# Sixteen own-token projections run between the steps of the state-space stage, with memory laid out anew

## The chip, the cores and the metric

The program runs on the 8 cores of one Trainium2 chip. Each core makes its own 256 tokens of one prompt of 2048 tokens and the 16 tokens of one sampled stream, 272 own tokens in all; cores exchange nothing. The metric is the device time in us of the slowest core. In the profile PE is TensorE (matmuls), PEld its weight loads, DVE is VectorE, ACT is ScalarE, POOL is GpSimd, SP is the queue that issues most DMAs.

## The reference

One layer has two branches over one input projection, and an output projection with a norm behind them:

```
z_s, xbc, dtr, q, k, v, z_a, qi, ki, wi = split(x @ w_in)
# state-space branch
xbc = silu(causal_conv4(xbc));  xs, B, C = split(xbc);  dt = softplus(dtr + dt_bias)
y = ssd_scan(xs, dt, -exp(a_log), B, C, state) + d_skip * xs
y_ssd = rms_norm_by_group(y * silu(z_s)) * norm_w
# attention branch: the 256 best keys of each query by an indexer, then softmax with a distance bias
score = sum_h wi_h * relu(qi_h . ki);  keys = top_k(score, 256)
att = softmax(q . k[keys] / sqrt(128) - slope * distance) @ v[keys] * silu(z_a)
# out
y = layer_norm(alpha * x + concat(y_ssd, att) @ w_out) * g + b
```

d_model is 1024, x has 1024 columns (16 heads of 64), B and C 2 x 128 each, q and z_a 8 heads of 128, k and v 2 heads of 128. K, V, ki, B and x are needed of all earlier tokens, so every core projects them for the whole prompt up to its own end; q, z_a, z_s, C and qi are needed of the core's own tokens alone.

## The kernel before

Every float32 matmul operand is kept as a rounded high part and the rest, a low part, and a product is three matmuls (`PARTS`): high by high, low by high, high by low. A projection block is 128 columns of `w_in`; a group is one block by one cut of tokens. Cuts are 512, 512, 512, 256 (`PRE_CUTS`, earlier tokens) and 272 (`OWN_CUT`, own tokens). A group is 8 k-tiles by 3 parts, 24 matmuls (L624), into one of four PSUM banks. A block's weights are loaded by SP (L546) into one of three slots (`NSW`), cast to the high part by ScalarE (L719) or GpSimd (L941), and the low part is subtracted by GpSimd (L943) in two halves over the raw weights.

Four stages run one after another, with a join of all engines between them.

`stage_project` makes all projections in an order written by `plan_projections` (L142). First the indexer's keys and queries and K; VectorE then chooses keys, 33 rounds of counting on VectorE (L1069 to L1083) with one count of each on ScalarE (L876, `sum_up`), then ties (L1156 to L1166). Meanwhile TensorE makes the second K block, V, and the raw blocks of `SPILL` (L135): B0, B1 and x7, whose chunks are stored to DRAM because their convolution must wait for VectorE. Between the chunks stand own-token groups, 10 by `OWN_EARLY` and 2 by `OWN_FIRST`, taken from the list q, za, zs of 24 blocks (L165). ScalarE stores the three masks ahead of the groups in `MASK_BEFORE` (L434) and so waits there for the choice to end. Then come x0 to x6, chunk by chunk, with the other own groups one after each chunk and one reloaded chunk of `SPILL` after each (15 in all). Of each chunk ScalarE writes a raw slot (three, `NRAW`), VectorE convolves (L1012, three of L1015), ScalarE applies SiLU (L918), TensorE turns it into rows two chunks later (L677), VectorE weighs it (L1224), and TensorE adds its state product four chunks later (L692). q is scaled and za and zs pass SiLU on ScalarE; all three are stored to DRAM (`q_sp`, `za_sp`, `zs_sp`).

`stage_ssd` (L1278) runs over three tiles: 128 own tokens, the 16 sampled ones, 128 own tokens. Of a tile n TensorE does `head` (turns x and B, sums), `sums(n, 0)`, `turn_y(n - 1)`, `sums(n, 1)`, `with_state`, `within`, `to_state`; VectorE, ScalarE and GpSimd answer in between. Ahead of a tile's `head` stands a wait for `y_done` of the tile before (VectorE L1692). After the tiles come the sampled tokens' attention (logits L1487, turning of the probabilities L1495, values L1510) and the mean squares (L1502), whose logarithm and exponential on ScalarE (L1570, L1572) end the stage. The same stage loads q, K, V, masks and distances from DRAM, splits them into parts (L1544, L1599, L1523, L1628, L1527, L1709, L1615) and makes the score bias on GpSimd (L1612).

`stage_attend` does the prompt's attention, `stage_out` the output projection and the norm.

## Time and profile before

| what | us |
|---|---|
| device time, median of 3 runs | 887.8 (885.07 to 889.52) |
| device time of the profiled run | 883.17 |
| its span, slowest core | 881.0 |
| its spans, all cores | 869.7 to 881.0 |

The span is cut by its stages: a row of windows gives for one stretch of time how long each engine was busy in it, how many instructions it ran, and the clock that TensorE was granted, as a share of 2.4 GHz (0.5 is 1.2 GHz). In the timeline each line is one instruction or several merged (x8), with its start and its busy time; matmuls overlap in the pipeline, so the price of a group is the distance between starts. The waits view names for each instruction that stood idle what ended the wait. In this kernel a stage's end is the same for all engines.

### The profile page before, as it was taken

What the parts mean: (1) busy time and instruction counts of PE and PEld (TensorE: products, weight loads), DVE (VectorE), ACT (ScalarE), POOL (GpSimd) and SP (SyncE); (2) the same over time, 40 slices, a digit from 0 to 9 for tenths busy, and PEclk for the clock granted to TensorE, in tenths of its full rate; (3) what the DMA queues carried; (4) which work ended last, traced back from release to release, by engine and by line L of the source; (5) the groups of instructions that cost most, each with busy time, mean ns of one, the idle gap of its engine ahead of it and who ended that gap; (6) DMA issues with size and microseconds to landing.
All of it is one profiled execution on the core that took longest, in us unless ns stands there. A gap on an engine that the chain in (4) does not pass through costs nothing. (4 is left out here: it accounts for less than half of the span.)

```text
span 881.0 us, 12095 instructions; the slowest of 8 cores (869.7 to 881.0 us)
## 1 busy us (share of the span) xinstructions
PE 766.0 (87%) x4664; PEld 665.2 (76%) x4664; DVE 630.0 (72%) x994; ACT 358.1 (41%) x651; POOL 225.8 (26%) x154
## 2 busy tenths in 40 slices
PE   3558998999998995799999999998595899999893
PEld 3535677999887885699999888886374688777893
DVE  2676767899999999969696455564568667666454
ACT  3223554266355542444343222224332554566322
POOL 4330004100673454425351110003464300004002
PEclk9788999999999997899999999998686999999997
DMA  8830001211442353224241000005910000021631
GB/s 212 235 115 14 13 35 50 105 52 53 133 125 97 122 158 118 61 86 139 86 139 44 24 25 2 1 2 159 341 52 25 24 1 13 13 89 34 238 122 51
DMA packets 42457, 75.02 MB, mean 85 GB/s; under 512 B 7328, under 2 KB 19776, under 8 KB 40608
## 3 DMA queue, kind: packets, MB, share of 16 engines
q1 hardware_dynamic: 27312, 52.37, 19.3%
q10 hardware_dynamic: 15088, 21.88, 7.4%
q8 instruction: 37, 0.61, 0.3%
q14 instruction: 20, 0.16, 0.1%
HBM read 59.64 MB, written 14.60 MB: 84 GB/s over the span
## 5 line engine op out<-in xcount | busy, mean ns | idle before, releaser
L624 PE MATMUL PS<-x_xh,x_wh 128*128 128x272 f32 (+6 forms) x744 | 256.8, 345 | 35.3 <-POOL x_wl L943 22.2
L624 PE MATMUL PS<-x_xh,x_wl 128*128 128x272 f32 (+6 forms) x744 | 251.2, 338 | 0.0
L624 PE MATMUL PS<-x_xl,x_wh 128*128 128x272 f32 (+6 forms) x744 | 251.0, 337 | 0.0
L624 PEld LDWEIGHTS PS<-x_xh,x_wh 128*128 128x128 f32 (+1 forms) x744 | 142.8, 192 | 52.7 <-issue 18.2
L943 POOL TENSOR_TENSOR x_wl<-w_raw_w_raw,x_wh 128x512 fp32r<-128x512 f32 (+1 forms) x86 | 128.8, 1510 | 161.5 <-ACT x_wh L719 158.8
L624 PEld LDWEIGHTS PS<-x_xl,x_wh 128*128 128x128 f32 (+1 forms) x744 | 142.2, 191 | 14.9 <-issue 0.7
L624 PEld LDWEIGHTS PS<-x_xh,x_wl 128*128 128x128 f32 (+1 forms) x744 | 142.4, 191 | 14.0 <-issue 0.3
L1015 DVE SCALAR_TENSOR_TENSOR state_acc<-raw_raw,all_par,state_acc 128x512 f32<-128x512 f32 (+2 forms) x156 | 115.4, 740 | 5.5
L1074 DVE TENSOR_SCALAR_CACHE_REDUCE spare_spare<-index_S,small_cand 128x2048 bf16<-128x2048 f32 (+1 forms) x66 | 99.3, 1542 | 0.0
L876 ACT ACTIVATE PS<-index_S,small_cand 128x1920 f32<-128x1920 f32 (+1 forms) x33 | 61.6, 1867 | 66.1 <-DVE small_cand L1083 49.1
L1012 DVE TENSOR_SCALAR state_acc<-raw_raw,all_par 128x512 f32<-128x512 f32 (+2 forms) x52 | 28.6, 551 | 71.8 <-ACT raw_raw L857 64.3
L941 POOL CAST x_wh<-w_raw_w_raw 128x512 fp32r<-128x512 f32 x34 | 29.2, 860 | 192.3 <-DMA w_raw_w_raw<-in_w_cols 192.3
L1970 DVE TENSOR_TENSOR low_slots_ptl<-PS,high_slots_pth 128x512 fp32r<-128x512 f32 x62 | 41.7, 687 | 30.7 <-ACT high_slots_pth L1904 30.4
L1060 DVE SCALAR_TENSOR_TENSOR index_S<-index_relu,all_wi,index_S 128x512 f32<-128x512 f32 (+2 forms) x70 | 46.8, 706 | 23.5 <-ACT index_relu L869 22.2
L869 ACT ACTIVATE index_relu<-PS 128x512 f32<-128x512 f32 (+2 forms) x70 | 36.6, 544 | 53.3 <-PE PS L656 37.8
L719 ACT CAST x_wh<-w_raw_w_raw 128x512 fp32r<-128x512 f32 (+1 forms) x52 | 31.1, 616 | 52.7 <-DMA w_raw_w_raw<-in_w_cols 28.5
L1904 ACT CAST high_slots_pth<-PS 128x512 fp32r<-128x512 f32 x62 | 35.3, 585 | 38.9 <-PE PS L1862 36.9
L2069 PE MATMUL PS<-out_mix_h,out_w_h 128*128 128x272 f32 x128 | 38.1, 297 | 1.0 <-PEq L1825 1.0
L615 PE MATMUL PS<-x_wl,x_xh 128*128 128x256 f32 (+1 forms) x136 | 38.2, 281 | 0.0
L615 PE MATMUL PS<-x_wh,x_xl 128*128 128x256 f32 (+1 forms) x136 | 38.2, 281 | 0.0
L615 PE MATMUL PS<-x_wh,x_xh 128*128 128x256 f32 (+1 forms) x136 | 38.1, 280 | 0.0
L2069 PE MATMUL PS<-out_mix_l,out_w_h 128*128 128x272 f32 x128 | 37.3, 291 | 0.0
(324 smaller groups left out, 1436.6 us busy)
## 6 DMA issues: line engine op xcount, KB each, us to landing
w_raw_w_raw<-in_w_cols SPq DMA_DIRECT2D x84, 256.0 KB, 3.4
out_raw_raw<-in_w_out SPq DMA_DIRECT2D x8, 1024.0 KB, 6.0
x_raw_x_raw<-in_x_T ACTq DMA_DIRECT2D x2, 2048.0 KB, 15.4
raw_sp<-staged_st ACTq DMA_DIRECT2D x9, 256.0 KB, 2.2
x_raw_x_raw<-in_x_T SPq DMA_DIRECT2D x1, 2048.0 KB, 18.6
v_sp<-staged_st ACTq DMA_DIRECT2D x8, 256.0 KB, 2.1
k_raw_k_raw<-k_sp SPq DMA_DIRECT2D x2, 1024.0 KB, 15.6
v_raw_v_raw<-v_sp SPq DMA_DIRECT2D x2, 1024.0 KB, 16.4
```

The lines of the kernel that those rows point to most:

```text
L615: last = mm(out, (xh, xl)[x][:, kt, c0 + t0:c0 + t0 + n_tok], (wh, wl)[a][:, slot - 1:slot + 1, kt, :], start=(kt == 0 and n == 0), stop=( ...
L624: last = mm(PS[0:cols, i % 4, 0:w], weight(a, slot)[:, kt, 0:cols], (xh, xl)[x][:, kt, c0:c0 + w], start=(kt == 0 and n == 0), stop=(kt == ...
L719: cp(weight(0, slot)[:, kk, 0:cols], weight(2, slot)[:, kk, 0:cols]).then_inc(w_hi, 1)
L869: ac(relu[0:SROWS[j], k % 2, 0:w], PS[0:SROWS[j], (4, 5, 7)[n % 3], 0:w], ACT.Relu).then_inc(relu_done, 1)
L876: ac(PS[:, 4:8, :].rearrange("p a c -> p (a c)")[:, 0:SEL[0][1]], codes, ACT.Sign, scale=-1.0, bias=cand[:, 0:1], accum_out=count[:, 0:1]) ...
L943: gp.tensor_tensor(weight(1, slot)[:, kk, 0:cols], raw_part, high_part, ALU.subtract).then_inc(w_lo, 1)
L1015: v.scalar_tensor_tensor(dst, src[:, j:j + W], wgt[j], dst, ALU.mult, ALU.add).then_inc(conv, 1)
L1060: ins_ = v.scalar_tensor_tensor(to, src, by, to, ALU.mult, ALU.add)
L1074: v.tensor_scalar(spare[0:SROWS[j], j - 1, 0:SEL[j][1]], code_view(j, n), cand[0:SROWS[j], j:j + 1], None, ALU.is_ge, ALU.add, accum_out=c ...
L1904: nc.scalar.copy(pt[0][:, s].rearrange("p h c -> p (h c)"), PS[:, PT_BANK[c % 3], :]).then_inc(pt_hi, 1)
L1970: v.tensor_tensor(pt[1][:, s].rearrange("p h c -> p (h c)"), PS[:, PT_BANK[c % 3], :], pt[0][:, s].rearrange("p h c -> p (h c)"), ALU.subt ...
L2069: last = nc.tensor.matmul(PS[:, f % 2, 0:OWNW], hi_lo[a][:, k, :], mp[x][:, k, :], start=(k == 0 and n == 0), stop=(k == NK - 1 and n == 2))
```

## The change

The 16 blocks of q and za leave the plan of `stage_project` (`own` holds zs alone) and become a list `MID`, run in `stage_ssd`. The plan gets a fourth raw block, x6, which is stored and reloaded like x7, and `OWN_EARLY` is 6. So x0 to x5 are made directly, with 20 reloaded chunks and no own groups among them. The own tokens' x (276 columns, two parts) gets a place of its own, `xo`, and keeps it, as do the three weight slots; the first three blocks of `MID` are loaded at the end of `stage_project`. In `stage_ssd` TensorE runs the 16 groups `own(k)` between the steps; the block of `own(k + 3)` is loaded by SP when `own(k)` is done, cast by ScalarE after `own(k + 1)`'s evacuation, subtracted by GpSimd. q goes from PSUM straight to its parts (ScalarE scales the high part, VectorE subtracts with `q_low`), and z_a waits in `za_mid` for one SiLU at the end, after which it is stored for `stage_attend`, whose SP and VectorE wait for that store.

What makes room: the steps use banks 0 to 3 and 6 (one bank pair for sums of both halves instead of two), and a ring of banks 4, 5, 7 serves the own groups, the sampled logits, the turned probabilities and values. The bias moves from GpSimd to VectorE and is loaded later (after the probabilities are turned), the values are loaded after the sampled values' product, cast at the stage's end on ScalarE, and both halves subtracted on VectorE; the copies into the sampled queries' blocks move from GpSimd to ScalarE. The sampled logits and their softmax move from behind the third tile into it.

```diff
-SPILL = [("B", 0), ("B", 1), ("x", 7)]
-OWN_EARLY = 10
+SPILL = [("B", 0), ("B", 1), ("x", 7), ("x", 6)]
+OWN_EARLY = 6
...
-    own = [("q", i) for i in range(8)] + [("za", i) for i in range(8)] + [("zs", i) for i in range(8)]
+    own = [("zs", i) for i in range(8)]
...
+MID = [("q", i) for i in range(AH)] + [("za", i) for i in range(AH)]
...
+                for s in sorted(range(NSW), key=lambda s: LAST_USE[LAST_IN[s]]):
+                    sp.wait_ge(proj, LAST_USE[LAST_IN[s]] + 1)
+                    sp.dma_start(w_raw[:, s], ins["w_cols"][w_index(*MID[s])]).then_inc(b.mw_in[s], 16)
...
+                def weights(k):
+                    sp.wait_ge(own_proj, k - NSW + 1)
+                    sp.dma_start(w_raw[:, k % NSW], ins["w_cols"][w_index(*MID[k])]).then_inc(b.mw_in[k % NSW], 16)
...
+                def own(k):
+
+                    to = PS[:, place(f"O{k}"), 0:OWNW]
+                    for kt in range(KT):
+                        if kt % 4 == 0:
+                            pe.wait_ge(w_lo, 2 * k + kt // 4 + 1)
+                        for n, (a, q) in enumerate(PARTS):
+                            last = mm(to, (wh, wl)[a][:, k % NSW, kt, :], (xo_h, xo_l)[q][:, kt, PRE - XO:],
+                                      start=(kt == 0 and n == 0), stop=(kt == KT - 1 and n == 2))
+                    last.then_inc(own_proj, 1)
...
+                head(0)
+                own(0)
+                own(1)
+                sums(0, 0)
+                own(2)
+                sums(0, 1)
+                own(3)
+                with_state(0)
+                own(4)
+                within(0)
+                to_state(0)
+                own(5)
...
+                weighted_values()
+                own(13)
                 pe.wait_ge(att_done, 2)
-                nc.tensor.transpose(PS[:, 1, 0:P], satt[:, :], b.ident[:, :]).then_inc(att_turned, 1)
+                nc.tensor.transpose(PS[:, 6, 3 * P:4 * P], satt[:, :], b.ident[:, :]).then_inc(att_turned, 1)
+                turn_y(2)
+                own(14)
+                own(15)
+                mean_squares()
...
+                def high(k):
+                    act.wait_ge(b.mw_in[k % NSW], 16 * (k // NSW + 1))
+                    cp(wh[:, k % NSW], w_raw[:, k % NSW]).then_inc(w_hi, 1)
+
+                def own(k):
+                    act.wait_ge(own_proj, k + 1)
+                    src = PS[:, bank(f"O{k}"), 0:OWNW]
+                    if k < AH:
+                        nc.scalar.mul(b.qp[0][:, k, 0:OWN], src[:, 0:OWN], HD ** -0.5 / SLOPES[k])
+                        nc.scalar.mul(b.qp[0][:, k, OWN:], src[:, OWN:], HD ** -0.5).then_inc(q_hi, 1)
+                    else:
+                        cp(za_mid[:, k - AH, :], src).then_inc(own_out, 1)
+                    if k and k + 2 < NMID:
+                        high(k + 2)
...
+                own(14)
+                own(15)
+                act.wait_ge(own_out, NMID - AH)
+                ac(za_mid[:], za_mid[:], ACT.Silu).then_inc(za_ready, 1)
+                act.wait_ge(za_ready, 1)
+                act.dma_start(b.za_sp.rearrange("h p c -> p h c"), za_mid[:]).then_inc(b.za_st, 16)
+                for i in range(2):
+                    act.wait_ge(v_in[i], 16)
+                    cp(values(b.vp[0], i), values(b.v_raw, i)).then_inc(v_hi, 1)
                 act.wait_ge(ms_ready, 1)
...
+                low(0)
+                low(1)
+                for q in range(2):
+                    last = gp.memset(sqp[q][:].bitcast(F32), 0.0)
+                last.then_inc(s_zero, 1)
+                low(2)
+                pool.wait_ge(d_in, 16)
+                skipped(0)
+                weighted(0)
+                low(3)
+                low(4)
+                scaled(0)
...
+                sp.wait_ge(p_turned, 2)
                 for j in range(2):
                     sp.dma_start(b.bias[:, j, 0:SEL[j][1]], ins["c_dist"][:, SEQ - SEL[j][1]:]).then_inc(dist_in[j], 16)
...
+                sp.wait_ge(o_ready, 1)
+                for i in range(2):
+                    sp.dma_start(values(b.v_raw, i), values(b.v_sp, i)).then_inc(v_in[i], 16)
...
             def _(sp):
+                sp.wait_ge(b.za_st, 16)
                 for n in range(NU):
```

## Rows read from the trace of the kernel before

**Rows 1.** Page, head: span of the slowest core.

```profile
span 881.0 us, 12095 instructions; the slowest of 8 cores (869.7 to 881.0 us)
```

**Rows 2.** Windows: length, PE, PEld, DVE, ACT, POOL busy (x), clock, DMA, GB/s.

```profile
320.00:345.40 25.40, 14.73 (x91) 13.79 (x90) 24.91 (x17) 4.89 (x10) 14.10 (x6) 0.84 0.51 163
345.40:375.90 30.50, 24.69 (x129) 21.99 (x129) 29.05 (x38) 13.70 (x26) 11.57 (x8) 0.85 0.23 72
375.90:597.50 221.60, 219.47 (x1405) 197.98 (x1404) 143.66 (x222) 72.22 (x216) 43.14 (x30) 1.00 0.18 54
597.50:685.40 87.90, 61.27 (x362) 46.92 (x360) 56.51 (x59) 32.57 (x42) 40.54 (x19) 0.77 0.44 144
685.40:881.00 195.60, 173.14 (x1050) 149.09 (x1050) 120.56 (x221) 92.13 (x122) 23.31 (x7) 0.95 0.20 66
```

**Rows 3.** Waits, 590 to 700 us, all engines: us in total, times, longest.

```profile
PE PS L1398 <- DVE ssd_y L1692: 9.7, 2, 8.5
...
PE PS L1433 <- DVE ssd_y L1692: 9.4, 1, 9.4
...
ACT decode_kh L1546 <- DMA sk_raw_sk_raw<-k_sp: 6.0, 1, 6.0
```

**Rows 4.** Timeline of TensorE, 491.5 to 511.5 us: start, busy us, instruction.

```profile
491.53 0.48 PE L624 MATMUL PS<-x_xh,x_wh 128*128 128x512 f32 x1
...
502.74 0.60 PE L677 MATMUL PS<-all_ident,state_acc 128*128 128x128 f32 x4
...
506.83 0.37 PE L624 MATMUL PS<-x_xh,x_wh 128*128 128x272 f32 x1
...
509.94 0.60 PE L677 MATMUL PS<-all_ident,state_acc 128*128 128x128 f32 x4
510.37 1.06 PE L692 MATMUL PS<-xw_xw,state_b_tok 128*128 128x128 f32 x8
511.18 0.48 PE L624 MATMUL PS<-x_xh,x_wh 128*128 128x512 f32 x1
```

**Rows 5.** Timeline of VectorE, 255 to 283 us: rounds of the choice.

```profile
257.87 0.16 DVE L1083 SCALAR_TENSOR_TENSOR small_cand<-small_hit,small_less 128x3 f32<-128x3 f32 x1
...
261.59 1.27 DVE L1083 SCALAR_TENSOR_TENSOR small_cand<-small_hit,small_less 128x3 f32<-128x3 f32 x1
```

**Rows 6.** Timeline of VectorE, 365 to 390 us: convolution steps of 512 tokens.

```profile
370.08 4.34 DVE L1015 SCALAR_TENSOR_TENSOR state_acc<-raw_raw,all_par,state_acc 128x512 f32<-128x512 f32 x3
...
386.77 2.33 DVE L1015 SCALAR_TENSOR_TENSOR state_acc<-raw_raw,all_par,state_acc 128x512 f32<-128x512 f32 x3
```

**Rows 7.** Page, parts 5 and 6: weight subtract, loads (KB each, us to landing).

```profile
L943 POOL TENSOR_TENSOR x_wl<-w_raw_w_raw,x_wh 128x512 fp32r<-128x512 f32 (+1 forms) x86 | 128.8, 1510 | 161.5 <-ACT x_wh L719 158.8
...
w_raw_w_raw<-in_w_cols SPq DMA_DIRECT2D x84, 256.0 KB, 3.4
...
k_raw_k_raw<-k_sp SPq DMA_DIRECT2D x2, 1024.0 KB, 15.6
```

**Rows 8.** Lines, 597.5 to 685.4 us, ScalarE and TensorE: busy us, mean ns.

```profile
L1502 PE MATMUL PS<-sq_sq,all_ones 128*128 128x272 f32 x16 | 5.2, 491 | 0.0
...
L1527 ACT CAST late_vh<-v_raw_v_raw 128x2048 fp32r<-128x2048 f32 x2 | 3.8, 1893 | 0.0
...
L1570 ACT ACT_TABLE_LOAD x1 | 1.3, 1283 | 0.0
...
L1550 ACT CAST decode_vh<-sv_raw_sv_raw 128x1024 fp32r<-128x1024 f32 x1 | 1.0, 1027 | 0.0
...
L1570 ACT ACTIVATE norm_row_factor<-PS,all_eps 128x544 f32<-128x544 f32 x1 | 0.7, 715 | 3.2 <-PE PS L1502 3.2
```

**Rows 9.** Lines, 597.5 to 685.4 us, VectorE and GpSimd.

```profile
L1676 DVE TENSOR_TENSOR ssd_y<-ssd_y,skip_skip 128x1024 f32<-128x1024 f32 (+1 forms) x3 | 10.9, 3625 | 0.3
...
L1612 POOL TENSOR_TENSOR late_bias<-mask_raw_mask_raw,late_bias 128x1920 f32<-128x1920 bf16 (+1 forms) x2 | 8.9, 4468 | 0.0
...
L1688 DVE TENSOR_TENSOR decode_vl<-sv_raw_sv_raw,decode_vh 16x256 fp32r<-16x256 f32 x1 | 4.7, 4723 | 0.0
```

More of the change, by code:

```diff
@@ L249 @@
 SLOTS = plan_slots()
+LAST_IN = [max(b for b in range(NBLK) if SLOTS[b][0] == s) for s in range(NSW)]
 for _b, (_s, _old) in enumerate(SLOTS):
@@ L328, in stage_project @@
         cand, less, hit, top, count, want, room, bar = (
-            b.small(n, [P, NSEL]) for n in ("cand", "less", "hit", "top", "count", "want", "room", "bar"))
+            b.small(i) for i in range(8))
         def mask_at(j):
@@ new lines, in weighted_values @@
+                def weighted_values():
+                    to = PS[:, place("PV"), 0:KVG * HD]
+                    pe.wait_ge(p_lo, 2)
+                    pe.wait_ge(s_v_lo, 1)
+                    for k in range(NKB):
+                        n = min(P, LS - k * P)
+                        for j, (a, q) in enumerate(PARTS):
+                            last = mm(to, spt[q][0:n, k * P:(k + 1) * P], svp[a][0:n, k, :],
+                                      start=(k == 0 and j == 0), stop=(k == NKB - 1 and j == 2))
+                    last.then_inc(o_ready, 1)
@@ new lines, in mean_squares @@
+                def mean_squares():
+                    pe.wait_ge(squared, 1)
+                    pe.wait_ge(s_new, NTI)
+                    for g in range(2):
+                        for f in range(4):
+                            last = mm(PS[:, 2 + g, 0:OWNW], b.ones[:, :], sq[:, 4 * g + f, :], start=(f == 0),
+                                      stop=(f == 3))
+                    last.then_inc(ms_ready, 1)
+                head(0)
+                own(0)
+                own(1)
+                sums(0, 0)
@@ new lines, in _ @@
+                own(2)
[6 more added lines that the diff above has]
+                own(5)
+                head(1)
+                own(6)
+                sums(1, 0)
+                turn_y(0)
+                own(7)
+                sums(1, 1)
+                with_state(1)
+                own(8)
+                within(1)
+                to_state(1)
+                own(9)
@@ new lines, in _ @@
+                ac(b.ldt[:], b.ldt[:], ACT.Ln).then_inc(ln_ready, 1)
+                for k in range(NSW):
+                    high(k)
+                head(0)
+                own(0)
+                own(1)
+                decay(0, 0)
+                own(2)
+                decay(0, 1)
+                own(3)
+                act.wait_ge(sk_in, 32)
+                cp(skp[0][:], sk_raw[:]).then_inc(s_k_hi, 1)
+                own(4)
+                key_high(0)
+                own(5)
+                head(1)
@@ new lines, in _ @@
+                own(6)
+                decay(1, 0)
+                own(7)
+                decay(1, 1)
+                act.wait_ge(q_lo, AH)
+                act.wait_ge(s_zero, 1)
+                for q in range(2):
+                    for g in range(KVG):
+                        last = cp(sqp[q][:, g, g * GH * NT:(g + 1) * GH * NT].rearrange("p (h t) -> p h t", t=NT),
+                                  b.qp[q][:, g * GH:(g + 1) * GH, OWN:])
+                last.then_inc(sq_ready, 1)
+                own(8)
@@ L2002, in stage_out @@
         NF_OUT = D // P
-        m = b.map("out", b.out_at)
+        m = b.map("out", b.d_at)
         yT = m("yT", [P, NF_OUT, OWNW])
```

621 lines of the change are left out of this document (360 added, 261 removed).

## The prediction

> **What bounds the kernel now.** The profiled execution spans 881.0 us on its slowest core [rows 1]; the device time of that run was 883.17 us, so 2.2 us lie around the span, and the median of the three runs shown is 887.8 us. I sum against the span and then put the change onto the median. Four views were read in this order: busy time by stretch, the waits of TensorE in the state-space stage, the instructions in order of time, and the groups by line and the DMA issues for prices.
>
> Cut into stretches [rows 2], the kernel has three limits that matter here. From 320 to 345.4 us VectorE finishes the choice of keys (24.91 of 25.40 us busy) and TensorE waits for it: 25.40 - 14.73 = 10.7 us idle. From 345.4 to 375.9 us VectorE works off what has queued behind the choice (29.05 of 30.50 us) and TensorE idles another 5.8 us. From 375.9 to 597.5 us TensorE is busy 219.47 of 221.60 us at a granted clock of 1.00, VectorE only 143.66: projections bind. From 597.5 to 685.4 us, the state-space stage, TensorE is busy 61.27 of 87.90 us at a mean granted clock of 0.77, and its two long waits are for one VectorE line, L1692, 9.7 and 9.4 us [rows 3]. So this stage has 26.6 us of idle TensorE, and at the higher of the two clock levels its work would be about 61.27 x 0.77 = 47 us (estimate from that row).
>
> **The price of a projection.** One group of 272 tokens is 24 matmuls: 506.83 to 509.94 us, 3.1 us. Two groups of 512 run from 491.53 to 502.74 us, 5.6 us each [rows 4]; one of 256 is put at half of that and a little, 2.9 us (estimate). A whole x block (three of 512, one of 256, one of 272) is 22.8 us. For 512 tokens the turning into rows is 0.43 us and the state product 0.81 us (509.94, 510.37, 511.18) [rows 4].
>
> **Part 1, the choice of keys.** By the plan, 13 of the 24 own-token groups stood ahead of 375.9 us and now 8 do: -5 x 3.1 = -15.5 us; the block x6 comes forward as a raw block: +22.8 us. TensorE gets 7.3 us more here. The 10.7 + 5.8 = 16.5 us of idle time hide that, so I cost it at nothing; without that cover it is +7.3 us. GpSimd prepares three weight blocks fewer in that time. A round of the choice whose small operation meets such a block shows it as 1.27 us in place of 0.16 us [rows 5], 1.1 us a block: -3 us (0 to -5).
>
> **Part 2, the projections up to 597.5 us.** VectorE's queue up to 375.9 us is the same, so both kernels stand there with two chunks of x0 made. Of the 221.6 us that follow, TensorE loses x6's 22.8 us and the 11 own groups left there, 11 x 3.1 = 34.1 us: 164.7 us remain. With the own groups go their weight loads, evacuations and stores, none of which binds here; x6 adds five stores and five reloads on ScalarE's queue, of the kind that x7 has now, two chunks ahead of their use. VectorE loses nothing, because x6's convolution is still done here, from reloaded chunks: 143.66 us for 46 chunks, 3.12 us each. While reloads last (20 chunks, beside x0 to x3), one pair of blocks costs TensorE about 22.8 + 2 x (3 x 1.24 + 0.6) = 31.4 us and VectorE 10 x 3.12 = 31.2 us. Before, an own group after each chunk of x0 and x1 left VectorE room; now neither engine hides the other, and TensorE's next turning stands behind VectorE's reloaded chunk. I add 2.8 us a pair, 11 us, for the chunks of 256 and 272 tokens, where TensorE has half the work and VectorE two chunks. A convolution of 512 whose three steps take 2.33 us took 4.34 us beside GpSimd's weights [rows 6]; that is why the allowance isn't smaller. Bounds: 0 (everything hidden) and 40 us (2 us a reloaded chunk). Result: 164.7 + 11 = 176 us, -46 us (-57 to -17).
>
> **Part 3, the state-space stage.** TensorE gets 16 x 3.1 = 49.6 us. Its work is then 47 + 49.6 = 97 us, more than the whole 87.9 us: this stage must grow, whatever is filled. The rest of the sum:
> Start as before, 2 us. The first weights must pass ScalarE, then GpSimd, before the first own group, and the clock is low there as it is now; two groups at half the clock cost 3.1 us more each: +6 us.
> Weights: each of 13 later blocks is 512 KB through SP's queue into the slot that the group three earlier has just left. Rows: a 256 KB load lands in 3.4 us and GpSimd subtracts 128x512 in 1.51 us, needed twice [rows 7]; ScalarE casts 128x1024 in 1.03 us [rows 8]. One turn is about 5 (estimate, twice the bytes) + 1 + 3 + 3.1 = 12 us for three groups, 4 us a group, against the 97 / 16 = 6 us that TensorE takes per group with the steps between. ScalarE waits for the load in front of the decays, and SP now waits for an own group in front of later loads. Both stand ahead of what needs them. I allow 5 us of waits (0 to 45: a load that lands as late as the 15.6 us of the key rows [rows 7] makes the turn 23 us, 7.6 us a group, 122 us for the 16).
> The other engines: GpSimd 32 subtracts of 1.51 us, 48 us onto 40.5 us less what it gives away (the bias of the scores, half the values, the low query parts, some 20 us); VectorE takes these, some 12 us onto 56.5 us [rows 2]; ScalarE has 16 casts, 16.5 us, and the evacuations onto 32.6 us. None of the three comes near 110 us.
> End: the last own group is followed on ScalarE by a gate table load (1.28), the gates (about 2.0, by the 1.89 us of 2048 columns), two value casts (1.89 each), a table and a logarithm (1.28 + 0.72) and a table and an exponential (about the same), 11.5 us with its evacuation of 0.5 [rows 8]. Before, the values had been cast long ago. The mean squares, 5.2 us at the low clock [rows 8], 4 us of the 97, lie beside it.
> Sum: 2 + 97 + 6 + 5 + 11.5 - 4 = 118 us, +30 us. With no wait and only 3 us of low clock it is 110 us; with every old wait kept it is 87.9 + 49.6 + 11.5 = 149 us.
>
> **A rule against it.** VectorE's sum of two SBUF tensors L1676 took 3.6 us in the mean, and a 16x256 subtract L1688 4.72 us, both beside long GpSimd work [rows 9]. The Trainium skill, page "SBUF — State Buffer", section "Who interferes with whom", says that a VectorE instruction with two SBUF inputs and a GpSimd instruction that reads SBUF can't run together, the second one waiting out the first; the trace agrees. By that rule the 32 subtracts moved here could each hold one of about 14 such VectorE instructions, and if half of these stood on the chain the sum would be 10 us higher. I don't take it, as GpSimd's new pieces are 1.51 us [rows 7] where the old ones were about 4.5 us [rows 9], and the old ones leave.
>
> **Part 4.** After 685.4 us only addresses change: 195.6 us as before [rows 2]. The new wait for the stored gates at its head is covered, since by the sum above the store is issued some 8 us earlier; without that cover it costs what a load takes, about 3.4 us [rows 7]. The xo tile of 276 columns costs TensorE nothing, as its groups still read 272.
>
> **Sum.** -3 - 46 + 30 = -19 us: span 862, run 864, and 887.8 - 19 = 869 us on the median. Put in one sentence: the same 49.6 us of matmuls is done elsewhere, and what is won is idle TensorE time (16.5 us at the choice, 26.6 us and the low clock in the state-space stage), less new waits and a longer end.
>
> **The rivals.**
> R1, everything fills: no added waits in part 2 and 110 us in part 3: -3 - 57 + 22 = -38, 850 us. For it: TensorE idles only 2.1 us in part 2 now [rows 2]. Against: the two engines are level there. Chance 0.15.
> R2, weights arrive late: SP's loads queue behind the key, state and gate rows, and with 122 us for the groups, the start and the end the stage takes 138 us: -3 - 46 + 50 = +1, 889 us. For it: the 15.6 us landing. Against: SP now issues fewer bytes ahead of each weight block. Chance 0.14.
> R3, slower: the engines of the state-space stage are in order, and own groups put between the steps lengthen the chain instead of filling its holes, so the stage keeps its old waits and reaches 149 us: -3 - 46 + 61 = +12, 900 us. It decides once the stage grows by more than 49 us. For it: both long waits are for VectorE, whose queue grows. Against: the first came behind a late key load, for which ScalarE waited 6.0 us [rows 3], the second beside GpSimd's bias work, twice 4.5 us [rows 9], and both are moved. Chance 0.13.
> R4, VectorE binds part 2 (40 us of stalls there): -3 - 17 + 30 = +10, 898 us. It would show as TensorE waiting at every reloaded chunk. Chance 0.08.
> That the projections don't move is excluded by the text: the plan no longer holds q and za.
>
> **How the numbers follow.** My forecast, 869 us (860 to 881), has 0.50. A measurement of this kernel can tell about 0.5% from no change, 4.4 us, so faster means below 883.4 and slower above 892.2 us. Faster: forecast and R1, and a little of R2: 0.67. Same: most of R2 and the forecast's upper edge: 0.13. Slower: R3 and R4, less what falls short: 0.20. The range takes in R1 and reaches up to just under R4: 848 to 896 us.
>
> **What would show it.** The projections should end near 548 us instead of 597.5 us, with TensorE's new waits at L677 and L692 for ScalarE and VectorE totalling about 11 us; TensorE idle between 320 and 376 us should shrink from 16.5 to about 9 us. The state-space stage should last near 118 us with a granted clock close to 1.00 after its first 10 us, own groups at 3.1 us, waits for weights of a few us, and some 8 us at its end in which TensorE does nothing while ScalarE loads tables. A stage over 137 us, or projections ending after 567 us, would make me wrong.

## The result and the profile after

The changed kernel takes 879.7 us in the median of four runs (874.95 to 879.98), the kernel before 887.8; the ratio is 0.9899 (0.9857 to 0.9941), so 8.1 us are won, where 19 us were forecast. Measured a second time beside the kernel before it took 879.0 us, ratio 0.9925 (0.9896 to 0.9954). Medians and ratios, here and below, are of executions in the fast state: in some executions the cores of one die ran longer at a lower granted clock, and those are left out.

A stretch is read here on each of the eight cores and given as the median of the eight: VectorE's first convolution step ends the choice of keys, TensorE's last state product ends the projections, its first score ends the state-space stage.

| stretch | before | after | change | forecast |
|---|---|---|---|---|
| to the end of the choice of keys | 345.4 | 343.2 | -2.2 | -3 |
| projections behind it | 252.4 | 219.3 | -33.1 | -46 |
| state-space stage | 85.4 | 113.2 | +27.8 | +30 |
| scores to the end | 192.1 | 197.2 | +5.1 | 0 |
| span | 875.6 | 872.0 | -3.6 | -19 |

The profiled executions are 3.5 us apart (883.17 and 879.68 us), less than the medians, because that of before lay 4.7 us under its own median. The windows of the changed kernel, on its slowest core, that answer to [rows 2]:

```profile
core 2: us, PE busy (x) PEld busy (x) DVE busy (x) ACT busy (x) POOL busy (x), PEclk, DMA share, GB/s
320.00:345.10 25.10, 24.36 (x167) 22.26 (x166) 24.69 (x14) 6.18 (x15) 19.93 (x10) 1.00 0.63 178
345.10:376.00 30.90, 21.94 (x88) 18.25 (x88) 27.13 (x38) 12.59 (x25) 8.37 (x6) 0.78 0.21 66
376.00:470.00 94.00, 81.45 (x474) 70.61 (x475) 73.94 (x121) 26.86 (x84) 6.64 (x4) 0.95 0.13 39
470.00:564.80 94.80, 89.60 (x552) 79.27 (x550) 61.03 (x101) 23.82 (x83) 3.32 (x2) 1.00 0.10 32
564.80:679.30 114.50, 102.63 (x743) 90.66 (x742) 59.10 (x78) 55.84 (x87) 63.42 (x43) 0.94 0.51 170
805.10:877.80 72.70, 53.46 (x408) 52.35 (x408) 32.55 (x65) 20.52 (x22) 5.11 (x1) 0.90 0.40 133
```

From 376 to 564.8 us TensorE is busy 81.45 + 89.60 = 171.1 of 188.8 us: 17.8 us idle, against 2.1 us before, and at 0.95 of the clock in the first half. The state-space stage is now nearly full: 102.6 of 114.5 us. TensorE's waits between 376 and 565 us (total, times, longest, in us; the first is 13.2 to 15.8 us on the eight cores):

```profile
PE PS L688 <- ACT state_acc L925: 15.8, 14, 2.5
PE PS L703 <- DVE xw_xw L1232: 2.1, 3, 1.2
```

L688 is the turning (L677 before), L925 the SiLU (L918). One period of a projected and a reloaded chunk of 512 shows how the wait comes about, TensorE's two turnings first, then ScalarE, then VectorE (start, busy time, what ran, idle time before it):

```profile
408.47 0.66 PE L688 MATMUL PS<-all_ident,state_acc 128*128 128x128 f32 x4 [1.05 <-ACT state_acc L925]
416.10 0.66 PE L688 MATMUL PS<-all_ident,state_acc 128*128 128x128 f32 x4 [1.06 <-ACT state_acc L925]
...
407.30 0.59 ACT L864 COPY raw_raw<-PS 128x512 f32<-128x512 f32 x1
407.77 0.64 ACT L925 ACTIVATE state_acc<-state_acc 128x512 f32<-128x512 f32 x1
411.24 0.63 ACT L925 ACTIVATE state_acc<-state_acc 128x512 f32<-128x512 f32 x1 [2.82 <-DVE state_acc L1023]
414.64 0.19 ACT L861 COPY raw_raw<-all_few 128x3 f32<-128x3 f32 x1 [2.77 <-PE PS L635]
414.93 0.59 ACT L864 COPY raw_raw<-PS 128x512 f32<-128x512 f32 x1
415.40 0.64 ACT L925 ACTIVATE state_acc<-state_acc 128x512 f32<-128x512 f32 x1
...
408.50 2.33 DVE L1023 SCALAR_TENSOR_TENSOR state_acc<-raw_raw,all_par,state_acc 128x512 f32<-128x512 f32 x3
410.75 0.54 DVE L1020 TENSOR_SCALAR state_acc<-raw_raw,all_par 128x512 f32<-128x512 f32 x1
411.32 2.33 DVE L1023 SCALAR_TENSOR_TENSOR state_acc<-raw_raw,all_par,state_acc 128x512 f32<-128x512 f32 x3
413.57 0.68 DVE L1228 COPY state_b_tok<-PS 128x512 f32<-128x512 f32 x1
415.55 0.55 DVE L1020 TENSOR_SCALAR state_acc<-raw_raw,all_par 128x512 f32<-128x512 f32 x1 [1.30 <-ACT raw_raw L864]
```

VectorE has convolved the reloaded chunk by 413.6 us. Its SiLU starts only at 415.40, because on ScalarE the evacuation of the next projected chunk stands ahead of it, and that waits 2.77 us for TensorE (414.64). TensorE, having ended that chunk, waits 1.06 us for the SiLU. Nobody is full: TensorE idles 1.06 us and VectorE 1.30 us in this period of 7.6 us (408.47 to 416.10).

### The profile page after: what moved, and what is told of

It is laid out like the page before. It is cut to its first block and busy times, and to the rows that moved or that the text cites. A ratio compares the mean times of both kernels' runs of the same rounds, so it can differ in the third digit from the quotient of the medians.

```text
span 877.8 us, 12040 instructions; the slowest of 8 cores (861.1 to 877.8 us)
## 1 busy us (share of the span) xinstructions
PE 769.4 (88%) x4664; PEld 668.1 (76%) x4664; DVE 622.4 (71%) x1013; ACT 359.4 (41%) x638; POOL 199.0 (23%) x140
## 5 line engine op out<-in xcount | busy, mean ns | idle before, releaser
L635 PE MATMUL PS<-x_xh,w_wh 128*128 128x512 f32 (+3 forms) x416 | 160.3, 385 | 17.0 <-DVE index_qs L1002 8.5
L635 PE MATMUL PS<-x_xh,w_wl 128*128 128x512 f32 (+3 forms) x416 | 156.8, 377 | 0.0
L635 PE MATMUL PS<-x_xl,w_wh 128*128 128x512 f32 (+3 forms) x416 | 156.5, 376 | 0.0
L950 POOL TENSOR_TENSOR w_wl<-w_raw_w_raw,w_wh 128x512 fp32r<-128x512 f32 (+1 forms) x54 | 86.4, 1610 | 145.5 <-ACT w_wh L730 143.2
L635 PEld LDWEIGHTS PS<-x_xh,w_wh 128*128 128x128 f32 (+1 forms) x416 | 81.3, 195 | 31.8 <-ACT index_qs L815 8.7
L1082 DVE TENSOR_SCALAR_CACHE_REDUCE spare_spare<-index_S,all_few 128x2048 bf16<-128x2048 f32 (+1 forms) x66 | 99.3, 1542 | 0.0
L635 PEld LDWEIGHTS PS<-x_xl,w_wh 128*128 128x128 f32 (+1 forms) x416 | 80.7, 194 | 15.0 <-issue 1.1
L635 PEld LDWEIGHTS PS<-x_xh,w_wl 128*128 128x128 f32 (+1 forms) x416 | 81.3, 195 | 13.9 <-issue 0.8
L883 ACT ACTIVATE PS<-index_S,all_few 128x1920 f32<-128x1920 f32 (+1 forms) x33 | 61.6, 1867 | 58.8 <-DVE all_few L1091 41.9
L635 PE MATMUL PS<-own_xo_h,w_wh 128*128 128x272 f32 (+2 forms) x200 | 60.2, 301 | 11.1 <-POOL w_wl L950 11.1
```

The costliest lines, as they stand in the source:

```text
L635: last = mm(PS[0:cols, i % 4, 0:w], weight(a, slot)[:, kt, 0:cols], x_of_tokens(x, kt, c0, w), start=(kt == 0 and n == 0), stop=(kt == KT ...
L883: ac(PS[:, 4:8, :].rearrange("p a c -> p (a c)")[:, 0:SEL[0][1]], codes, ACT.Sign, scale=-1.0, bias=cand[:, 0:1], accum_out=count[:, 0:1]) ...
L950: gp.tensor_tensor(weight(1, slot)[:, kk, 0:cols], raw_part, high_part, ALU.subtract).then_inc(w_lo, 1)
L1082: v.tensor_scalar(spare[0:SROWS[j], j - 1, 0:SEL[j][1]], code_view(j, n), cand[0:SROWS[j], j:j + 1], None, ALU.is_ge, ALU.add, accum_out=c ...
```

## The experiments

All of them, with the stretches as above. "Ratio" is to the kernel before, run beside each, with its 95% interval. Each stretch comes from one profiled execution: the projections of unchanged code gave 219.3, 219.4 and (out_order) 216.3 us, so 3 us there tell nothing.

| kernel | us | ratio | choice | projections | state-space | rest |
|---|---|---|---|---|---|---|
| changed, again | 879.0 | 0.9925 (0.9896-0.9954) | 340.5 | 219.4 | 114.3 | 197.2 |
| turn_later | 867.7 | 0.9811 (0.9778-0.9844) | 341.3 | 208.2 | 114.4 | 193.3 |
| fewer_steps | 865.6 | 0.9774 (0.9751-0.9798) | 340.6 | 206.9 | 114.0 | 198.4 |
| later_fewer | 861.0 | 0.9729 (0.9709-0.9749) | 343.4 | 197.0 | 114.7 | 195.2 |
| silu_order | 878.0 | 0.9924 (0.9899-0.9949) | 342.4 | 215.8 | 115.9 | 195.8 |
| silu_soon | 971.8 | 1.0975 (1.0906-1.1045) | 340.6 | 307.7 | 115.3 | 196.7 |
| three_spilled | 891.4 | 1.0064 (1.0031-1.0097) | 340.7 | 233.1 | 114.1 | 197.7 |
| spill_alone | 873.0 | 0.9860 (0.9835-0.9886) | 339.5 | 242.5 | 86.0 | 192.6 |
| spill_later | 875.3 | 0.9881 (0.9855-0.9907) | 343.1 | 243.5 | 87.0 | 191.9 |
| half_moved | 868.9 | 0.9818 (0.9797-0.9839) | 339.6 | 227.2 | 96.8 | 194.6 |
| x3_spilled | 873.0 | 0.9847 (0.9821-0.9873) | 343.9 | 210.9 | 114.2 | 195.3 |
| x3_half | 871.2 | 0.9838 (0.9812-0.9863) | 341.8 | 229.1 | 96.8 | 197.1 |
| later_end | 867.6 | 0.9804 (0.9772-0.9835) | 341.5 | 209.2 | 112.2 | 195.8 |
| out_order | 871.0 | 0.9858 (0.9833-0.9882) | 342.7 | 216.3 | 114.0 | 192.3 |
| later_out | 866.7 | 0.9793 (0.9763-0.9822) | 343.0 | 209.4 | 114.4 | 192.9 |
| later_end_out | 864.0 | 0.9765 (0.9744-0.9785) | 340.5 | 209.5 | 112.0 | 193.1 |

**What stalls the projections.** Three edits of the changed kernel, alone and together. turn_later moves every turning and state product one chunk later on TensorE and VectorE; fewer_steps shortens VectorE's work on reloaded chunks by leaving out three of the four steps of their convolution, which prices that work:

```diff
-                    if n >= 2 and convs[n - 2] in pre_of:
-                        turn(convs[n - 2])
-                    if n >= 4 and convs[n - 4] in pre_of:
-                        state(convs[n - 4])
+                    if n >= 3 and convs[n - 3] in pre_of:
+                        turn(convs[n - 3])
+                    if n >= 5 and convs[n - 5] in pre_of:
+                        state(convs[n - 5])
...
```

> The changed kernel with the turning of every chunk (and its state product) one convolution later in TensorE's and VectorE's order; nothing is left out. Theory A (order on ScalarE): in a pair of a projected and a reloaded chunk the SiLU of the reloaded chunk stands on ScalarE behind the evacuation of the next projected chunk, so TensorE's turning can't start before that evacuation; with a turning one step later TensorE no longer waits for it. The 15.8 us that TensorE waits at L688 between 376 and 565 us fall below 5 us, the projections end near 553 us instead of 564.8, and the time is about 868 us against 880. Theory B (VectorE has too much to do while chunks come back): the wait only moves to other instructions, the projections end at 562 us or later and the time stays within 3 us of 880.

```diff
+                        back_again = i >= NMADE
...
-                        for j in range(1, 4):
+                        for j in range(1, 1 if back_again else 4):
```

> The changed kernel, with only the first of the four steps of the convolution for the 20 reloaded chunks: three steps are left out, some 2 us of VectorE time a chunk, 40 us in all. Theory A (the SiLU of the reloaded chunk stands behind the next evacuation on ScalarE): VectorE's load isn't what TensorE waits for, so at least 9 us of the 15.8 us at L688 stay, about 0.5 to 1 us a pair, and the projections end between 553 and 565 us. Theory B (VectorE's load): the waits at L688 go below 4 us and the projections end at 548 us or earlier, the time being near 862 us.

> Both experiments on the stretch of projections together: turning one step later, and only the first of the four steps of the convolution for the 20 reloaded chunks (three steps are left out). Alone each shortened the stretch from the choice's end to the last state product from 219 to 207 or 208 us. Theory AB (two separate causes, the order on ScalarE and VectorE's load, of about 11 us each): the stretch falls to 196 to 199 us, the time to about 857 us. Rival (both relieve the same wait): it stays at 205 us or more, the time at 865 us.

turn_later: the stretch fell from 219.3 to 208.2 us, and TensorE's matmuls no longer waited for ScalarE at L688. What is left, over the whole stretch on core 1, is waiting for VectorE:

```profile
PE PS L678 <- DVE all_ldt L1212: 6.9, 1, 6.9
PE PS L703 <- DVE xw_xw L1232: 6.2, 6, 2.1
PE PS L688 <- DVE xw_xw L1232: 5.8, 5, 2.2
```

fewer_steps came out between its two theories: the stretch was 206.9 us, and after 376 us the wait at L688 was 8.2 us on every core, neither kept nor gone (core 0, 13.2 us in the changed kernel):

```profile
PE PS L688 <- ACT state_acc L925: 8.2, 11, 1.1
```

Together they gave 197.0 us, as theory AB said: -11.1, -12.4 and together -22.3 us. So there are two costs, and they add up: too little slack in the chain of steps, and VectorE's load.

Is it the SiLU's place on ScalarE that makes the first? silu_order alone moves that:

```diff
+            def silu_once(k):
+                if k not in given:
+                    given.append(k)
+                    silu_of(convs[k])
...
                     for k in {0: (), 1: (), 2: (0, 1)}.get(n, (n - 1,)):
-                        silu_of(convs[k])
+                        silu_once(k)
+                    if n > 2 and i >= NMADE:
+                        silu_once(n)
```

> The changed kernel with one thing moved on ScalarE alone: the SiLU of a reloaded chunk stands right behind its convolution, ahead of the evacuation of the next projected chunk; TensorE's and VectorE's orders are those of the changed kernel. Theory A (that place on ScalarE is what TensorE's turning waits for): TensorE's waits at L688 for ScalarE from 376 us on fall from 15.8 us to under 6 us; VectorE now gets some evacuations later, so the stretch of projections falls to 211 to 215 us, less than the 208 of the turning one step later, and the time to about 873 us. Rival (the turning one step later helped by giving VectorE's chunks more time, wherever the SiLU stands): waits and stretch stay at 15 and 219 us, the time at 879 us.

> The changed kernel with one thing moved on ScalarE alone: the SiLU of a reloaded chunk stands right behind its convolution, ahead of the evacuation of the next projected chunk. In the run before of this kind (971.8 us) my edit lost one SiLU, 51 instead of 52, so that each turning waited for the SiLU of the chunk after its own; here every SiLU is made. Theory A (that place on ScalarE is what TensorE's turning waits for): the waits at L688 for ScalarE from 376 us on fall from 15.8 us to under 6 us, the stretch of projections from 219 to 211 to 215 us, the time to about 873 us. Rival (the turning one step later helped by giving VectorE's chunks more time, wherever the SiLU stands): waits and stretch stay at 15 and 219 us, the time at 879 us.

silu_soon, the same edit with the lost SiLU, took 971.8 us, ratio 1.0975 (1.0906 to 1.1045): it prices not the order but one chunk less of slack, of which more below. silu_order's stretch is 215.8 us, no shorter than that of out_order, whose projections are the changed kernel's, and TensorE still waited, 11.9 to 14.6 us by core (L695 is L688 here; core 3, from 376 us on):

```profile
ACT state_acc L932 <- DVE state_acc L1030: 50.2, 19, 3.8
PE PS L695 <- ACT state_acc L932: 13.2, 10, 2.1
```

Theory A in its narrow form falls; its rival is nearer. With the SiLU first, ScalarE stands waiting for VectorE (50.2 us; in the changed kernel 26 to 29 us by core) and the next evacuation comes late instead. What costs is the whole ring, evacuation, convolution, SiLU, turning, run through with one period of slack by engines that work in order; a period more of slack frees it, a swap inside the ring doesn't. Which step of the ring gains most from that period no run separates.

**What the two parts of the change are worth.** three_spilled takes x6 out of the changed kernel's `SPILL` again; spill_alone puts it into that of the kernel before; spill_later adds the later turning to that. The edit of spill_alone:

```diff
-SPILL = [("B", 0), ("B", 1), ("x", 7)]
-OWN_EARLY = 10
+SPILL = [("B", 0), ("B", 1), ("x", 7), ("x", 6)]
+OWN_EARLY = 6
```

> The changed kernel without the fourth spilled block: x6 is projected among the x blocks again, the 16 own projections stay in the state-space stage. Theory S (the spill earns what it moves): TensorE does 22.8 us more after the choice of keys and saves a quarter of the 24 us of stalls and extra work there, +17 us, so about 897 us; TensorE's idle time between 320 and 376 us grows by up to 20 us. Rival: the spill's gain is eaten by the stalls that it brings, and the time stays within 4 us of 880.

> The kernel before with the fourth spilled block alone: x6 is projected ahead of the choice's end, 8 own-token groups stand ahead of it as in the changed kernel, the other 16 between the chunks of x0 to x5; the state-space stage is the old one. Theory M (the move of the 16 projections is worth nothing by itself): the stretch after 376 us has 164.7 + 16 x 3.1 = 214 us of TensorE work in place of 221.6 us and no stalls, since own groups stand between the chunks, so the time is 7 to 8 us below that before, as low as the changed kernel, about 880 us. Rival (the move carries the gain): the time stays within 3 us of 888 us.

> The kernel before with the fourth spilled block and the turning one step later, the 16 own projections left among the x blocks. Theory F (the order on ScalarE cost nothing while an own-token group stood behind each projected chunk, and became a stall only when those groups left): the stretch of projections stays within 3 us of the 242.5 us of the fourth spilled block alone, and the time near 873 us. Rival (the order costs 11 us whatever stands between the chunks, and the kernel before paid it too): 232 us and 862 us.

The move of the 16 projections without the fourth raw block loses: 891.4 us, ratio 1.0064 (1.0031 to 1.0097). TensorE then has little to do ahead of the choice's end, as the window shows (8.33 of 21.20 us busy), and x6 costs 13.8 us behind it, 3 less than expected:

```profile
320.00:341.20 21.20, 8.33 (x43) 7.94 (x42) 20.82 (x14) 2.96 (x6) 10.34 (x4) 0.72 0.32 115
```

The fourth raw block without the move gains more than the change did: 873.0 us, ratio 0.9860, 7 us below theory M. Its projections have own-token groups between the chunks and hardly a stall, 205.36 of 208.60 us busy at full clock:

```profile
376.00:584.60 208.60, 205.36 (x1353) 187.00 (x1351) 148.12 (x218) 70.73 (x207) 53.42 (x36) 1.00 0.22 72
```

And there the later turning does nothing (243.5 against 242.5 us), as theory F said: the short ring cost nothing as long as a group stood behind each chunk. So in the changed kernel the fourth block carries the whole gain; the move saves 23.2 us of projections (242.5 to 219.3), adds 27.2 us to the state-space stage, and is a small loss until the stalls are taken out. With the later turning it saves 34.3 us and is a gain of some 5 us (0.9811 against 0.9860, whose intervals still touch).

**Half of the move.** half_moved, with the later turning, moves the 8 query projections only; the gates stand among the x blocks.

```diff
-MID = [("q", i) for i in range(AH)] + [("za", i) for i in range(AH)]
+MID = [("q", i) for i in range(AH)]
...
-    own = [("zs", i) for i in range(8)]
+    own = [("za", i) for i in range(8)] + [("zs", i) for i in range(8)]
...
```

> The turning one step later, with only the 8 query projections moved into the state-space stage; the 8 gate projections are made among the x blocks again and stored there. Theory H (the first groups fill TensorE's idle time in the stage and are nearly free, the later ones make it longer): the stage falls from 114 to 95 us or less, the stretch of projections grows by 8 x 3.1 = 25 us less the stalls that they fill, about 22 us, and the time is 868 us or less, as low as with all 16 moved. Rival (each moved group costs the same, 28 / 16 = 1.7 us): the stage falls to 99 or 100 us only, and the time is about 876 us.

The stage is 96.8 us, between the two bounds: the first 8 groups cost it 96.8 - 85.4 = 11.4 us, 1.4 each, the other 8 114.4 - 96.8 = 17.6 us, 2.2 each, and TensorE needs 3.1 us for one. The projections got 227.2 - 208.2 = 19 us longer for 24.8 us of groups. The two sides cancel: 868.9 against 867.7 us.

**Fewer pairs.** x3_spilled and x3_half, both with the later turning, spill x3 in the place of x6 and bring it back one chunk in three.

```diff
-SPILL = [("B", 0), ("B", 1), ("x", 7), ("x", 6)]
+SPILL = [("B", 0), ("B", 1), ("x", 7), ("x", 3)]
...
-            if len(reloads) < len(back):
+            made += 1
+            if len(reloads) < len(back) and (made <= 15 or made % 3 == 0):
                 reload()
...
```

> The turning one step later, with x3 spilled in the place of x6: x7 still comes back beside x0 to x2, one chunk beside each projected chunk, and the five chunks of x3 come back one in three beside x4 to x6, so that fewer projected chunks have a reloaded chunk beside them; nothing is left out. Theory B (VectorE can't keep up where each projected chunk has a reloaded one beside it): 5 of the 20 pairs are relieved, a quarter of the 11 us that this cause costs, so the stretch of projections falls from 208 to about 205 us and the time to 865 us. Rival (VectorE's work costs TensorE the same wherever it stands): 208 us and 868 us.

> The same with x3 in the place of x6, the turning one step later, and only the 8 query projections in the state-space stage, the 8 gate projections standing among the x blocks. Theory H (the stalls that are left in the stretch of projections are filled by the gate groups, and the first 8 groups cost the stage 1.4 us each, the other 8 2.2 us): stretch 226 us, stage 97 us, 0 to 3 us below the version with all 16 moved, 865 to 868 us. Rival (with fewer pairs there are no stalls left to fill): the stretch is 230 us, the time 870 us or more.

Neither won: projections 210.9 and 229.1 us. So relieving five pairs in this way saves nothing that shows; whether the edit costs something of its own, and where VectorE's share of the stalls comes from, was not followed further. Why x3_spilled is 5 us slower than turn_later stays open too: its choice, its projections and its rest were each 2 to 3 us longer.

**The end of the state-space stage.** On ScalarE, in the changed kernel, from the last own group on, and TensorE's first score:

```profile
667.11 0.39 ACT L1653 COPY gates_za_mid<-PS 128x272 f32<-128x272 f32 x1 [2.21 <-PE PS L1467]
667.51 1.28 ACT L1737 ACT_TABLE_LOAD   x1
668.80 2.02 ACT L1737 ACTIVATE gates_za_mid<-gates_za_mid 128x2176 f32<-128x2176 f32 x1
671.27 3.70 ACT L1742 CAST late_vh<-v_raw_v_raw 128x2048 fp32r<-128x2048 f32 x2 [0.45 <-ACT gates_za_mid L1737]
674.98 1.28 ACT L1744 ACT_TABLE_LOAD   x1
...
678.30 0.66 ACT L1746 ACTIVATE norm_row_factor<-norm_row_factor 128x544 f32<-128x544 f32 x1
...
679.27 0.76 PE L2111 MATMUL PS<-late_kh,late_qh 128*128 128x512 f32 x1 [8.53 <-PEq L1390]
```

later_end gives six heads their SiLU earlier, while ScalarE waits, and one value cast to GpSimd:

```diff
+                ac(za_mid[:, 0:6, :], za_mid[:, 0:6, :], ACT.Silu).then_inc(za_ready, 1)
                 act.wait_ge(k_in[1], 16)
...
-                ac(za_mid[:], za_mid[:], ACT.Silu).then_inc(za_ready, 1)
+                ac(za_mid[:, 6:, :], za_mid[:, 6:, :], ACT.Silu).then_inc(za_ready, 1)
...
+                gp.tensor_copy(values(b.vp[0], 1), values(b.v_raw, 1)).then_inc(v_hi, 1)
```

> The turning one step later, and the end of the state-space stage shortened: the gates of the first six heads get their SiLU (with its table) while ScalarE waits before the last two own groups, and one of the two value casts is done by GpSimd; nothing is left out. Theory E (ScalarE's chain of table loads and casts after the last own group sets the end): TensorE's idle time ahead of the first score falls from 8.5 us to about 4.5 us, the stage from 114 to 110 us, the time by 4 us to about 864 us. Rival (VectorE's subtract of the values, which waits for both casts, ends last): the idle time stays above 7 us and the time at 868 us.

The idle time fell to 5.1 us and the stage by 2.2 us. Both theories were half right: the chain on ScalarE got shorter, and then VectorE's two subtracts of the values ended last (664.55 us on core 6, ScalarE's last instruction at 663.76). What held them differs by core. On core 6 they waited 1.6 us for GpSimd's cast, which took 3.89 us there. On the other seven that cast took 1.93 to 1.96 us, and VectorE had no idle time ahead of them: its subtract of the keys, 2.28 us alone, took 3.97 us beside the cast, which had begun 0.1 us earlier (core 1). The waits of core 6, then the two instructions on core 1:

```profile
PE PS L2116 <- PEq L1390: 5.1, 1, 5.1
DVE late_vl L1984 <- POOL late_vh L1812: 1.6, 1, 1.6
...
655.16 1.95 POOL L1812 CAST late_vh<-v_raw_v_raw 128x2048 fp32r<-128x2048 f32 x1 [1.94 <-PE PS L1467]
655.29 3.97 DVE L1890 TENSOR_TENSOR late_kl<-k_raw_k_raw,late_kh 128x2048 fp32r<-128x2048 f32 x1
```

The time didn't move measurably (0.9804 against 0.9811), and in the profiled execution the rest was 2.5 us longer.

**The rest.** The changed kernel was run again for the stretch from the scores to the end, and out_order moves two loads there:

```diff
-                sp.dma_start(lng[:, :], ins["ln_g"].partition_broadcast(P)).then_inc(ln_in, 16)
-                sp.dma_start(lnb[:, :], ins["ln_b"].partition_broadcast(P)).then_inc(ln_in, 16)
                 for f in LATER[1:]:
                     load(f)
+                    if f == NF_OUT - 3:
...
```

> The changed kernel once more, for the stretch from the first score to the end, whose addresses alone are changed: over the cores it lasted 197 us in the median, against 192 us before, and TensorE waited in it for output weights that landed late. Theory D (the eight cores reach the output weights closer together and hold each other up there, by chance): about 192 to 195 us in this execution. Rival (the new addresses or queues make the loads late): 197 us again, with the same waits for the output weights. Time about 880 us either way.

> The changed kernel with the two 512 KB loads of the final normalisation moved on SP's queue behind three more of the output weights; nothing is left out. From the first score to the end the changed kernel took 197 us twice, against 192 us before, with TensorE waiting for output weights that land late. Theory Q (those loads share the engines of the transfers with the weights just when the cores come close together): the stretch falls to about 194 us and the time by 3 us to 876 us. Rival (the weights of eight cores hold each other up by themselves): 197 us, 879 us.

> The turning one step later and the two loads of the final normalisation behind three more of the output weights; nothing is left out. Theory Q: 1 to 3 us below the 868 us of the turning one step later, as there the stretch from the first score to the end was 193 us already. Rival: 868 us.

The stretch was 197.2 us again in the changed kernel, and 192.3 with the loads moved, 191.9 to 192.8 on all eight cores; the time fell from 879.0 to 871.0 us. Of these 8 us the stretch accounts for 5; the projections, which the edit doesn't touch, were 3 us shorter in this execution. later_out, the same edit on top of the later turning, gained 1 us (866.7 against 867.7 us), too little to tell from no change. In windows of 5 us of the output projection, the changed kernel (core 2) shows the DMA engines full or nearly so (share 1.04, then 0.79, at over 300 GB/s), then an idle TensorE (1.43 of 5 us busy), then a granted clock of 0.66, partly the lower of the two levels:

```profile
815.00:820.00 5.00, 5.00 (x41) 4.98 (x41) 1.82 (x1) 0.00 (x0) 0.00 (x0) 1.00 1.04 306
820.00:825.00 5.00, 1.43 (x12) 1.21 (x10) 0.00 (x0) 1.52 (x1) 0.00 (x0) 1.00 0.79 311
825.00:830.00 5.00, 4.28 (x22) 4.21 (x23) 4.59 (x8) 2.57 (x3) 0.00 (x0) 0.66 0.00 2
```

and out_order (core 4) at the same place:

```profile
813.00:818.00 5.00, 5.00 (x42) 5.00 (x41) 1.47 (x2) 2.19 (x2) 0.00 (x0) 1.00 0.40 115
818.00:823.00 5.00, 5.00 (x42) 4.98 (x42) 2.04 (x7) 0.49 (x1) 0.00 (x0) 1.00 0.32 128
823.00:828.00 5.00, 4.86 (x39) 4.62 (x38) 3.46 (x7) 2.46 (x3) 0.00 (x0) 1.00 0.85 322
```

Theory Q holds: the two loads of 512 KB took the transfers when the next output weights were wanted. Why the kernel before, with the same order of loads, lost nothing (192.1 us) isn't shown. Of fifteen profiled executions with that order, the eight in which the eight cores began their scores with a standard deviation of 2.1 to 3.0 us had a stretch of 194.6 to 198.4 us, the seven with 3.5 to 5.0 us one of 191.9 to 195.8 us: cores that come close together seem to crowd each other's loads, but no run changed that alone.

**The best version.** later_end_out joins the three edits.

> Three edits together, nothing left out: the turning one step later, the shortened end of the state-space stage, and the two loads of the final normalisation behind three more of the output weights. If the three are separate, the stretches are 208, 112 and 192 to 193 us after the choice of keys, 2 us below the 866.7 us of the first and third alone: about 865 us. If the shortened end is given back after it, as it was before (867.6 against 868.2 us), the time stays at 867 us.

864.0 us, ratio 0.9765 (0.9744 to 0.9785): 209.5, 112.0 and 193.1 us as expected, and by the medians the shortened end isn't given back (2.7 us below later_out). It beats both kernels, the changed one by some 15 us.

## Why the prediction was right and wrong

The direction was right and the time lies in the range, but 8 us were won and not 19: in the profiled executions part 2 gave 13 us less than its sum and part 4 cost 5 us that it put at nothing. Step by step:

**Part 2 failed, in one term: the allowance for stalls.** "I add 2.8 us a pair, 11 us" measured 24 us (188.8 - 164.7): 15.7 us more of idle TensorE (17.8 against 2.1), 94 x (1 - 0.95) = 4.7 us (an estimate) by the lower granted clock from 376 to 470 us, and 3.7 us that I can't assign. Of the waits that it named as its sign, "about 11 us" at L677 and L692, there were 15.8 + 2.1 = 17.9 us. The bounds (0 to 40) held the 24 us. The reason given, that neither engine hides the other where their sums are level (31.4 against 31.2 us), was half of it: VectorE's load is worth 12 us (fewer_steps, by some 40 us less of VectorE's work). The other half, 11 us (turn_later), can't be read from sums: it is the length of the ring against its slack, and the prediction's sum named only VectorE's chunk in it, not ScalarE's evacuation and SiLU behind it, though its sign named a wait for ScalarE. The rest of the part held: x6 came ahead of the choice's end at no cost (the choice didn't end later in any kernel with it).

**Part 4 failed.** "Only addresses change, 195.6 us as before" was +5.1 us in the medians. The loads in `stage_out` collided (out_order): 1 MB that is needed later stands ahead of the weights on SP's queue. The step that failed is that a stage with unchanged instructions keeps its time; why the same order cost nothing in the kernel before stays open.

**Part 1 was right in its numbers, the second partly by luck.** TensorE's idle time from 320 to 376 us is 56.0 - 24.36 - 21.94 = 9.7 us (forecast: 9), the choice ends 2.2 us earlier (3). But in the median of the cores VectorE's rounds (from the first L1083 to the last, L1091 after) took 126.8 us in place of 133.8, and what stands between them and the first convolution 41.4 us in place of 37.4. On the slowest cores GpSimd made 15 weight subtracts in place of 24 during the rounds, and 12 in place of 9 behind them. Part 1 had the three blocks fewer, but not that others would move behind the rounds.

**Part 3 was right in the sum** (113.2 us for 118, +27.8 for +30) and in the end: TensorE idles 8.5 us (8), ScalarE needs 667.11 to 678.96 = 11.9 us from the last own group (11.5). Two terms inside the sum were off. The 6 us for two first groups at the low clock weren't there: the first own group took 3.1 us (570.71 to 573.81 us). The clock fell later, to 0.89 from 620 to 650 us with TensorE busy all the time, and so TensorE's busy time came to 102.6 us all the same, for the 97 + 6 of the sum:

```profile
620.00:650.00 30.00, 30.00 (x197) 26.11 (x197) 16.92 (x22) 10.42 (x18) 15.02 (x10) 0.89 0.25 79
```

Waits for weights were 0.5 us for the 5 allowed, so R2 is out; the two long waits of [rows 3] are gone, so R3 is out. The Trainium skill's rule ("SBUF — State Buffer", "Who interferes with whom"), by which 10 us would have come on top, shows here in single pieces and cost TensorE half a microsecond. Of GpSimd's 32 subtracts 28 took 1.26 to 1.34 us and four 2.25 to 3.20 us, each of these beside a VectorE instruction with two SBUF inputs; behind the last, of 3.20 us, TensorE waited 0.45 us. VectorE's sum that took 3.6 us before [rows 9] is now L1859 and takes 1.43 us in the mean:

```profile
L1859 DVE TENSOR_TENSOR ssd_y<-ssd_y,skip_skip 128x1024 f32<-128x1024 f32 (+1 forms) x3 | 4.3, 1431 | 0.2
...
L1757 POOL TENSOR_TENSOR w_wl<-w_raw_w_raw,w_wh 128x512 fp32r<-128x512 f32 x32 | 45.3, 1436 | 115.2 <-ACT w_wh L1644 115.1
...
665.29 0.39 PE L1467 MATMUL PS<-own_xo_h,w_wh 128*128 128x272 f32 x1 [0.45 <-POOL w_wl L1757]
```

R4's mechanism, VectorE binding the projections, was there at some 12 of its 40 us.

**What the sentence of the sum missed.** It put the gain down to idle TensorE time filled by the move. The runs show that the spilled block alone fills the choice's idle time and gains 1.4%, and that moving the 16 groups takes away as much as it fills: those groups were what hid the ring.

## What to carry to other kernels

Work that can stand anywhere isn't only load: between dependent steps of in-order engines it is the slack, so before it is moved out, follow one period of the chain through every queue and count how many periods late each consumer runs; sums of busy time, even of the right engines, say nothing of it. Where a change has two parts, price each alone against the kernel before; here one part held all of the gain. A stage in which "nothing changes" still has its transfers and the other cores: look at what its loads wait for when everything ahead of it moves.

## What the runs showed of the hardware that was not expected

One chunk less of slack is far dearer than one more is worth. In silu_soon each turning waited for the SiLU of the chunk after its own; the time rose by 94 us over silu_order's 878.0. On its slowest core, from 376 to 650 us, TensorE waited 76 us for SiLUs, ScalarE 119 us in its evacuations for TensorE, and VectorE 114 us for these evacuations: the engines took turns. The granted clock was lower too, 0.73 in two windows of 30 us in which TensorE was busy 19.3 and 20.5 us:

```profile
410.00:440.00 30.00, 19.27 (x70) 15.79 (x71) 16.55 (x24) 5.82 (x14) 3.29 (x2) 0.73 0.06 18
470.00:500.00 30.00, 20.51 (x81) 17.15 (x80) 13.14 (x21) 4.63 (x11) 0.56 (x1) 0.73 0.03 10
```

And two loads of 512 KB, issued 3 us ahead of a weight load on the same queue (808.25 and 808.72, the weights at 811.48 us), cost a stage in which nothing was changed 5 us, by way of 3.6 us of idle TensorE and the lower clock behind it.
